# The experts' first block holds rows of the first four token tiles only; its gates go on at the output

### What is the reference?

```
def hier_moe(h, router_gw, router_gb, router_ew, router_eb, exp_w13, exp_w2):
    xt = h.reshape(B * T, D)                       # 640 rows of 1024
    lg = (xt @ router_gw + router_gb)              # 4 groups
    gsel = jnp.argmax(lg, axis=-1)
    le = (xt @ router_ew + router_eb).reshape(B * T, N_GROUPS, EXP_PER_GROUP)
    le_sel = jnp.take_along_axis(le, gsel[:, None, None], axis=1)[:, 0]
    pe = jax.nn.softmax(le_sel, axis=-1)
    topv, topi = lax.top_k(pe, TOP_K_IN_GROUP)     # 2 of 4 experts
    ...
    hid = jnp.einsum('nd,edf->nef', xt, exp_w13)   # 1024 -> 2*256
    a, bgl = jnp.split(hid, 2, axis=-1)
    act = jax.nn.silu(a) * bgl * gate[:, :, None]
    out = jnp.einsum('nef,efd->nd', act, exp_w2)   # 256 -> 1024
    return out.reshape(B, T, D)

def block(x, mod, ...):
    h = rmsnorm(x, norm1_g) * (1.0 + scale1) + shift1
    mix, new_lru, new_gla = mixer(h, ...)          # RG-LRU and gated linear attention, then w_out
    x = x + gate1 * mix
    h = rmsnorm(x, norm2_g) * (1.0 + scale2) + shift2
    x = x + gate2 * hier_moe(h, ...)
    return x, new_lru, new_gla
```

### What does the change do?

Block 0 now has 64 rows of the first expert of its wave and 64 of the shared one, all from tiles 0 to 3. Places 64 to 95 of these two experts move to the last 32 rows of blocks 1 and 2, and where an expert has fewer than 64 rows in the first four tiles, `fill_up` raises its count to 64, so that rows of the last tile get places behind. `early_block` writes the row numbers of block 0 while the last tile is routed, and a gather of its own reads them. ScalarE takes over both copies of the turned rows of blocks 0 and 1. The gate is multiplied in at a block's output (`add_rows`) and no longer in `activate`; the table of gates is built after `hidden(1)` rather than before it. The ring of first weights is refilled by another order: load 4 waits for block 1 and not for block 0. Also moved: two transposes and copies share one semaphore now (not shown), and a difference of modulation rows is formed an iteration earlier.

```diff
         block_cols = [0, 1, 2, 4, 5, 6, 7, 9, 10, 11, 14, 15, 12]
         load_cols = [0, 3, 1, 2, 4, 5, 6, 7, 9, 8, 10, 11, 14, 13, 15, 12]
         load_slot = [0, 1, 2, 3, 0, 2, 1, 3, 0, 2, 1, 3, 0, 1, 2, 3]
-        freed_by = [None] * 4 + [0, 1, 2, 2, 3, 4, 5, 6, 7, 8, 9, 9]
+        freed_by = [None] * 4 + [1, 1, 2, 2, 3, 4, 5, 6, 7, 8, 9, 9]
         load2_slot = [0, 1, 2, 3, 4, 0, 2, 1, 3, 4, 0, 2, 1, 3, 0, 4]
-        freed2_by = [None] * 5 + [0, 1, 2, 2, 3, 4, 5, 6, 7, 8, 9]
+        freed2_by = [None] * 5 + [1, 1, 2, 2, 3, 4, 5, 6, 7, 8, 9]
         NB = len(block_cols)
         W1 = 3
         W3 = 3
 
+        EARLY = 64
+        early_rows = slice(0, EARLY)
+
         def block_loads(u):
-            own, wave = block_cols[u], block_cols[u] // NG
-            return load_cols.index(own), load_cols.index(shared_col[wave]) if wave in shared_col else None
+
+            own, wave = load_cols.index(block_cols[u]), block_cols[u] // NG
+            if wave == 0:
+                a, d = load_cols.index(0), load_cols.index(shared_col[0])
+                return [a, a, d, d] if u == 0 else [own] * 3 + [a if u == 1 else d]
+            return [own] * 3 + [load_cols.index(shared_col[wave]) if wave in shared_col else own]
 
         sact = tmp[:, 10 * N + 2 * D:10 * N + 2 * D + 2 * DE].rearrange("p (b f) -> p b f", b=2)
         act_sb = vtok[:, DC * D:DC * D + 2 * DE].rearrange("p (b f) -> p b f", b=2)
...
                 e = expert_of(n)
                 if n == 4:
                     load2(n, e)
-                sp.wait_ge(hid, freed_by[n] + 1)
-                load13(n, e)
+                if n != 6:
+                    sp.wait_ge(hid, freed_by[n] + 1)
+                    load13(n, e)
+                if n == 5:
+                    sp.wait_ge(hid, freed_by[6] + 1)
+                    load13(6, expert_of(6))
                 if n > 4:
                     sp.wait_ge(y_done, 2 * (freed2_by[n] + 1))
                     load2(n, e)
...
 
 
 
+            def gather_early():
+
+                pool.indirect_dma_start(gx[:, 0, :], None, h2_d[0:NS, :], rows_at(slot_tok[:, 0:1]),
+                                        bounds_check=NS - 1, oob_is_err=False).then_inc(gx_in[0], 16)
+
             def gather(u):
                 b = u % 3
                 e = block_cols[u]
...
+                if u in (3, 10, 11):
                     pool.wait_ge(back_out[(u - 2) % 3], 16 * ((u - 2) // 3 + 1))
                 if u >= 3 + W1:
                     pool.wait_ge(normed, u - 3 - W1 + 1)
...
+            pool.wait_ge(early_routed, 1)
+            for i in range(2):
+                pool.wait_ge(h2_out[i], 16 * ST // 2)
+            gather_early()
             pool.wait_ge(routed, 1)
             for i in range(2):
                 pool.wait_ge(h2_out[i], 16 * ((NT - i + 1) // 2))
-            gather(0)
             gather(1)
             gather(2)
...
                 settle()
                 A(rt[:, 1, t:t + 1], st[:, 3, t:t + 1], ACT.Sqrt, bias=st[:, 0, t:t + 1], scale=1 / D).then_inc(roots, 1)
 
+            def take_x(u):
+
+                for half, turned, taken in ((0, first_turned, first_taken), (1, x_turned, x_taken)):
+                    act.wait_ge(turned, u + 1)
+                    A(xgT[:, u, 4 * half:4 * half + 4, :].rearrange("p k n -> p (k n)"), ps[:, 0, 512 * half:512 * half + 512],
+                      ACT.Copy).then_inc(taken, 1)
+
+            take_x(0)
             act.wait_ge(gready, 1)
             A(r4[:, 1, :, :], r4[:, 0, :, :], ACT.Exp).then_inc(gexp, 1)
             act.wait_ge(eready, 1)
@@ -1143,9 +1169,8 @@
                     act.wait_ge(act_ready, u - 1)
                 A(sact[:, u % 2, :], ms[:, u % 2, 0:DE], ACT.Silu).then_inc(silu, 1)
 
-            act.wait_ge(x_turned, 1)
-            A(xgT[:, 0, KD // 2:, :].rearrange("p k n -> p (k n)"), ps[:, 0, 512:D], ACT.Copy).then_inc(x_taken, 1)
             silu_of(0)
+            take_x(1)
 
             def row_roots(u):
 
...
                 if t == 1:
                     pe.wait_ge(summed, 1)
                     mm(ms[:, 1, 384:384 + NE], ones[:, :], csum[:, 0, :], start=True, stop=True, skip_group_check=True)
+                if t == NT - 1:
+                    pe.wait_ge(summed, 2)
+                    mm(ms[:, 1, 400:400 + NE], ones[:, :], csum[:, NT - 2, :], start=True, stop=True, skip_group_check=True)
...
                     mm(ps[:, 2, 0:3 * P], ident[:, :], sg0[:, 0:3, :].rearrange("p g v -> p (g v)"), start=True, stop=True,
                        skip_group_check=True)
 
-            keep_going(3)
+            keep_going(4)
             rank(NT - 1)
-            pe.wait_ge(summed, 2)
+            pe.wait_ge(summed, 3)
             mm(ps[:, 1, 512:512 + NE], ones[:, :], csum[:, NT - 1, :], start=True, stop=True, skip_group_check=True).then_inc(counted, 1)
-            table(NT - 1)
-            keep_going(6)
-
             def gates_by_place():
                 pe.wait_ge(gates_placed, 1)
                 for n in range(2 * NT):
...
                 for k in range(KD):
                     i = nc.tensor.transpose(ps[:, 0, k * P:(k + 1) * P], step_of(gx[:, u % 3, :], k), ident[:, :])
-                    if u == 0 and k == KD // 2 - 1:
+                    if u < 2 and k == KD // 2 - 1:
                         i.then_inc(first_turned, 1)
                 i.then_inc(x_turned, 1)
 
             def hidden(u, ks):
                 b = u % 2
-                if u == 0:
-                    pe.wait_ge(first_taken, 1)
+                if u < 2:
...
                 else:
                     pe.wait_ge(x_taken, u + 1)
-                own, shared = block_loads(u)
...
-                pe.wait_ge(e13_in[load_slot[own]], 16 * (own // 4 + 1))
-                if own == 2:
-                    pe.wait_ge(e13_head, 16)
-                if shared is not None:
-                    pe.wait_ge(e13_in[load_slot[shared]], 16 * (shared // 4 + 1))
+                loads = block_loads(u)
+                for n in sorted(set(loads)):
+                    pe.wait_ge(e13_in[load_slot[n]], 16 * (n // 4 + 1))
+                    if n == 2:
+                        pe.wait_ge(e13_head, 16)
                 if u >= 2:
                     pe.wait_ge(act_ready, u - 1)
                 for k in ks:
-                    if u == 0 and k == KD // 2:
...
 
             turn_x(0)
+            table(NT - 1)
             hidden(0, range(KD))
             turn_x(1)
-            gates_by_place()
             for u in range(NB):
 
                 if u + 1 < NB:
@@ -1647,6 +1670,8 @@
                     turn_x(u + 2)
                 if u + 1 < NB:
                     hidden(u + 1, range(KD // 2, KD))
+                if u == 0:
+                    gates_by_place()
                 output(u)
             pe.wait_ge(moe_done, 1)
             n_over = pe.value_load(eidi[0:1, NOV:NOV + 1], min_val=0, max_val=NOV)
@@ -1965,10 +1990,9 @@
...
@@ -2084,12 +2108,17 @@
                     dve.wait_ge(summed, 1)
                 if t == 0:
                     V.tensor_copy(csum[:, 0, :], r16[:, 2, 0, :]).then_inc(summed, 1)
-                elif t == NT - 1:
+                elif t >= NT - 2:
                     tt_(csum[:, t, :], csum[:, t - 1, :], r16[:, 2, t, :], ALU.add).then_inc(summed, 1)
                 else:
...
+
+            def early_ends(row):
+
+                return by_group(row)[:, ::NG - 1, :]
 
             def put(t):
 
@@ -2098,8 +2127,17 @@
                 link(tt_(oh_scr[:, :, t, :], r16[:, 0:2, t, :], rk, ALU.mult))
                 mine = rank.rearrange("p (i t) -> p t i", i=2)[:, t, :]
                 link(V.tensor_reduce(mine, oh_scr[:, :, t, :], AX.X, ALU.add))
+                if t == NT - 2:
+
+                    link(ts_(early_ends(lack), early_ends(ms[:, 1, 400:400 + NE]), -1.0 / P, EARLY / P, ALU.mult, ALU.add))
                 tt_(sel_a[:, :, t, :], place_rank[:, :].rearrange("p (a n) -> p a n", a=1).to_broadcast([P, 2, P]),
                     mine.rearrange("p (i a) -> p i a", a=1).to_broadcast([P, 2, P]), ALU.is_equal).then_inc(placed, 1)
+
+            def fill_up():
+
+                dve.wait_ge(summed, 2)
+                link(stt(early_ends(lack), early_ends(lack), 0.0, early_ends(in_wave[:, 0, :]), ALU.max, ALU.mult))
+                link(tt_(early_ends(csum[:, NT - 2, :]), early_ends(csum[:, NT - 2, :]), early_ends(lack), ALU.add))
 
             def gather_table(t):
...
             def fill_shared(wave, dst_rows, src_rows):
 
                 src = shared_col[wave]
+                if wave == 0:
+                    chain(V.tensor_copy(dst_rows(slice(CAP, P), 1), src_rows(slice(EARLY, CAP), 0)))
+                    return V.tensor_copy(dst_rows(slice(CAP, P), 2), src_rows(slice(EARLY, CAP), src))
                 for b, c in enumerate(block_cols[u] for u in range(NB) if block_cols[u] // NG == wave):
                     i = V.tensor_copy(dst_rows(slice(CAP, P), c), src_rows(slice(32 * b, 32 * b + 32), src))
```

(128 more changed lines are left out.)

### Where does the old version spend its time?

The page is one execution under the profiler, slowest core; times in us unless marked ns, Lnnn a source line. Parts: engine busy times, 40 slices in busy tenths (PEclk is TensorE's granted clock), DMA queues, the critical chain, the costliest instruction groups (busy, mean ns, idle before and its releaser), DMA issues.

```text
span 558.1 us, 7642 instructions
## 1 busy us (share of the span) xinstructions
PE 520.2 (93%) x2924; PEld 262.6 (47%) x2924; DVE 288.1 (52%) x629; ACT 193.5 (35%) x357; POOL 87.7 (16%) x100
## 2 busy tenths in 40 slices
PE   3899999999999999999999999987999999999980
PEld 2445545554443666555645555553534454333320
DVE  4521754949520393411153654557556656656661
ACT  6322279993321231243432211221000154334450
POOL 4000000000430211000000000004022255442423
PEclk9999999999999999999999999988999999999995
DMA  8997646104680960440004492469989999999521
GB/s 321 387 289 225 203 138 239 38 1 136 241 301 1 287 222 2 129 158 0 1 1 145 135 400 111 152 239 305 394 309 370 410 411 412 401 381 389 195 90 70
DMA packets 62327, 120.52 MB, mean 216 GB/s; under 512 B 11649, under 2 KB 29394, under 8 KB 60626
## 3 DMA queue, kind: packets, MB, share of 16 engines
q1 hardware_dynamic: 54088, 104.23, 52.6%
q0 software_dynamic: 8064, 15.75, 7.7%
q10 hardware_dynamic: 138, 0.04, 0.0%
HBM read 112.36 MB, written 21.27 MB: 239 GB/s over the span
## 4 chain that ended last, share of the span: by engine, by line
PE 58%; DVE 3%; DMA 2%; ACT 1%; issue 1%; POOL 0%; SPq 0%; POOLq 0%; ACTq 0%; DVEq 0%
PE ps L1499 12%; PE ms L1599 12%; PE ps L1212 11%; PE ps L1633 5%; PE ms L1595 5%; PE ps L1629 2%; PE ps L1572 2%; PE ms L1472 1%; PE ps L1613 1%; DMA sg<-in_state_gla_dram 1%; PE ps L1439 1%; DMA mixT<-h_rows,slot_tok 1%; PE ps L1429 1%; PE ps L1382 1%; PE ps L1463 1%
## 5 line engine op out<-in xcount | busy, mean ns | idle before, releaser
L1212 PE MATMUL ps<-r,wring 128*128 128x512 f32 (+1 forms) x512 | 143.5, 436 | 1.5 <-ACT mixT L998 0.9
L1212 PEld LDWEIGHTS ps<-r,wring 128*128 128x128 f32 x512 | 78.9, 191 | 67.3 <-issue 66.9
L1499 PE MATMUL ps<-wring,mixT 128*128 128x512 f32 x160 | 72.3, 598 | 0.3 <-DVE mixT L1996 0.3
L1599 PE MATMUL ms<-wring,tmp 128*32 128x512 f32 x288 | 66.3, 599 | 0.0
L772 POOL DMA_INDIRECT mixT<-h_rows,slot_tok x13 | 17.2, 1322 | 181.2 <-DVE slot_tok L2158 170.8
L1499 PEld LDWEIGHTS ps<-wring,mixT 128*128 128x128 f32 x160 | 29.2, 190 | 31.2 <-issue 31.2
L1286 PE MATMUL ps<-wring,r 128*128 128x512 f32 x80 | 35.6, 598 | 0.5 <-issue 0.5
L1144 ACT ACTIVATE tmp<-ms 128x256 f32<-128x256 f32 x13 | 5.0, 383 | 77.6 <-PE ms L1599 48.9
L1117 ACT ACTIVATE gd<-xres 128x512 f32<-128x512 f32 x10 | 6.3, 630 | 56.7 <-DVE xres L2035 56.7
L1286 PEld LDWEIGHTS ps<-wring,r 128*128 128x128 f32 x80 | 14.8, 190 | 19.9 <-issue 19.8
L1155 ACT ACTIVATE tmp<-xres 128x512 f32<-128x512 f32 x20 | 12.6, 630 | 33.2 <-DVE xres L2345 33.2
(11 more groups left out here) (380 smaller groups left out, 845.5 us busy)
## 6 DMA issues: line engine op xcount, KB each, us to landing
wring<-in_ada_w_dram SPq DMA_DIRECT2D x12, 2048.0 KB, 10.9
wring<-in_exp_w_dram SPq DMA_DIRECT2D x7, 2048.0 KB, 12.6
wring<-in_w_in_dram SPq DMA_DIRECT2D x16, 512.0 KB, 4.8
r<-in_exp_w_dram SPq DMA_DIRECT2D x4, 2048.0 KB, 13.1
wring<-in_exp_w_dram SPq DMA_DIRECT2D x8, 1024.0 KB, 7.0
tmp<-in_exp_w_dram SPq DMA_DIRECT2D x4, 2048.0 KB, 15.3
wring<-in_w_out_dram SPq DMA_DIRECT2D x2, 2048.0 KB, 12.2
vtok<-in_exp_w_dram SPq DMA_DIRECT2D x4, 1024.0 KB, 11.3
```

The costliest lines, as they stand in the source:

```text
L1212: i = mm(d, lhsT, r, start=first, stop=last)
L1499: i = mm(product(f"mx{t}")[:, half * 512:(half + 1) * 512], mixT[:, k, t * P:(t + 1) * P], w[:, k, :], start=(k == 0), stop=(k == KD - 1))
L1599: i = mm(ms[r:r + 32, b, :], xgT[:, b, k, r:r + 32], w[:, k, :], start=(k == 0), stop=(k == KD - 1), skip_group_check=True)
```

### How long did it take before?

| | |
|---|---|
| time, median of 3 | 560.46 us (560.26 to 561.13) |
| span of the profiled execution | 558.1 us |
| TensorE busy | 520.2 us, 93% |
| VectorE busy | 288.1 us, 52% |
| ScalarE busy | 193.5 us, 35% |
| GpSimd busy | 87.7 us, 16% |
| share of TensorE in the chain that ended last | 58% |
| moved by DMA | 120.52 MB, mean 216 GB/s |

### Faster or slower?

Change in run time: +1.6%.

| | before | changed |
|---|---|---|
| time, median | 560.36 us (560.20 to 561.13) | 569.83 us (569.76 to 569.86) |
| ratio | | 1.0163, 95% interval 1.0148 to 1.0177 |
| span of the profiled execution | 558.1 us | 568.0 us |
| bytes moved by DMA | 120.52 MB | 120.52 MB |
| TensorE busy | 520.2 us | 519.7 us |

The kernel is 9.5 us slower. Its work is the same; it waits more.

A forecast was written before the change was run, and what follows sets the result against it. The prediction took TensorE, without gaps from block 0's first product to the last, as the bound. From 560.5 us it took off 6.4 for the earlier start and added 1.0 for the hole: about 555.1 us, range 552.8 to 559.0.

The forecast's parts named there:

- Start of block 0: Routing's end, before block 0: first product at about 379.3 us instead of 385.69, 6.4 us earlier, with its gather landing at 376.5.
- The product of 8.38 us keeps its length.: Block 0's product on TensorE: claimed to take 8.38 us as before, so no gain or loss was counted.
- Hole before block 1: Between block 0's product and block 1's: block 1's gather may land up to 2.4 us late; 1.0 us was taken.
- From block 0's first product to the last one TensorE has no gap that counts.: TensorE across all blocks: the change is worth the earlier start of block 0, less any hole opening behind it.
- no stall is likely there: Before block 3's product: load 4 issued about 17 us ahead, against a landing of 13.9 us, at most 17.5.
- The late release: Load 4 waits for block 1: no cost in the sum; it and load 5 can fill DMA's hole at 404 to 408 us.
- overflow block: Behind the other blocks: padding to 64 places pushes last-tile rows past capacity; over 12 us more, about 568 us.
- the gates applied at the output: Gates built later on VectorE: claimed to delay only block 0's rows; the 2.15 us gate table only changes places.

### Why was the prediction wrong?

It forecast 555.1 us, the kernel took 569.8, against 560.4 before. The main cause of the outcome is that a load of expert weights for block 10 (load 13 of the first weights, counted from 0) came 8.7 us late, at a point where TensorE had never waited before. Block 10's product started at 511.2 us and not at 503.7, and ran 2.2 us longer on the slowed clock. Together these are 9.7 us, and the kernel lost 9.5. The load was late because eight of its sixteen parts were: they landed 21.6 to 23.5 us after the issue, the other eight after 8.1 to 10.2 us.

- Start of block 0. The prediction had its first product 6.4 us earlier; it was 4.7 us. The gather was taken at the 4.4 us of the kernel before. It took 7.0 us; it now runs beside the last tile's store and two weight loads, which is the likely reason and was not tested.
- "The product of 8.38 us keeps its length." It took 7.1 us. Before, it followed 2.7 us of waiting and ran in part at the lower level of the clock (granted 0.50 from 386 to 388 us); now the clock stayed at 1.00. This 1.3 us was a gain that the sum didn't have.
- Hole before block 1. The prediction named up to 2.4 us and set one microsecond aside. TensorE stood idle for 2.6 us, and the granted clock then fell from the upper level (2.4 GHz) towards the lower (1.2 GHz), to 0.59 and 0.55 from 392 to 396 us, so half of block 1's product took 5.34 us instead of 3.57. Of 4.7 and 1.3 us, 1.2 were left at block 3. Even with no later loss the kernel would have gained 1.2 us and not 5.4.
- "From block 0's first product to the last one TensorE has no gap that counts." This is the step that failed: TensorE waited 8.7 us for the weights of block 10. The one check behind it, "no stall is likely there", held the issue of load 4, the first weights that now wait for block 1, against their use in block 3, and there it was right: block 3 didn't wait. But the DMA queues are full (share 1.01 to 1.03) from 425 us until past 500, and nothing looked at the loads behind. Most loads are issued three blocks ahead of their use; load 4 went out at 394.3 us for a product at 421.2. Load 13 is freed by block 8 and read by block 10. It had 15 us, took 12.5, and so had 2.6 us to spare; the load behind it had 2.4.
- The late release was priced at nothing. It leaves the DMA queues idle for most of the 8 us between 396 and 404 us (share 0.44 and 0.03, before 1.00), and that comes out of everything behind. With only the release made late in the kernel before, and nothing else changed, it took 568.7 us against 559.7. So the release alone would have been enough. But it isn't what holds the changed kernel back: with the release and the order of its loads as before, the kernel still took 568.2 us, against 559.4 before beside it.
- A term that was not in the sum. The change also deals the rows of every expert to other places of its blocks: an expert's first 64 rows fill places 0 to 63, so with more than 64 rows all its empty places lie behind them, where before they lay spread over places 0 to 95. With the release and the order of the loads as before, GpSimd's new wait taken out and TensorE held back, the kernel still took 567.6 us, with a wait of 5.6 us for the same load, of which eight parts landed 8.3 to 8.7 us after the issue and eight after 15.8 to 20.5. In the trace the last block's store keeps all sixteen DMA engines busy before (share 0.92 to 1.04) and half of them after (0.54 to 0.58). The rows that half of the engines carry in excess delay those engines' part of each weight load, and a load is there only with its slowest part. This explanation rests on the traces and on elimination; the new places were not run alone.
- The Trainium skill, "DMA: Bandwidth & Descriptors", section "Why a DMA increments its semaphore by 16 and not by 1", says that a DMA runs on up to 16 engines which finish independently and that only all 16 together mean that the data is there. The traces agree: the sixteen parts of the load for block 10 landed within 4.4 us before and over 15.3 us in the changed kernel, and TensorE's product began after the last.
- The slower end that was named, an overflow block, didn't come: 1280 rows and 120.52 MB moved in both. A slow outcome got a chance of 0.10, for a mechanism that had nothing to do with the one that came.
- What held: nothing shows a cost of the gates applied at the output. VectorE was busy 287.5 us after and 288.1 us before, and TensorE waited for none of them.

Two causes are each enough here, the hole in the queues and the uneven rows, and their losses don't add: late release alone 9.1 us, everything else without it 7.9 us (567.6 against 559.7), all together 9.5 us. They look different in the load for block 10. With the late release alone all its parts were late, the first after 11.5 us. In the changed kernel the first came after 8.1 us, as before, and only eight were late, as one would expect of the uneven rows. Behind both stands one fact, the 2.6 us that this load had to spare while DMA was full.

### What carries over to other kernels?

When an engine shows no waits and the DMA share beside it is at 1.0, list each load's landing against its first use before moving anything: any delay beyond the smallest of these margins is paid in full, and that margin need not be near the change. Here it lay some 100 us behind. Time that full queues lose once is lost for all that follows, so a buffer freed one block later must be paid for with a transfer that can go out in its stead. And the order of rows in a gather is a choice of which DMA engines work: spread empty places over all of them. When a load comes late, look at its sixteen parts: late from the first one on, or late in half of them only, are two different causes.

### What did the runs show of the hardware?

- One and the same indirect store kept all sixteen DMA engines busy when its rows stood spread over the places (share 0.92 to 1.04), and only half of them for 0.9 us when the empty places stood together (0.54 to 0.58). The two stores of the last block took 2.0 us for 112 rows and 2.0 us for 96.
- The sixteen parts of one 2 MB load landed 8.1 to 12.5 us after its issue in the kernel before. With the rows at the new places eight landed after 8.1 to 10.2 us and eight after 21.6 to 23.5.
- The DMA share, a mean over the engines, doesn't show this while the queues are full: 1.01 to 1.03 in both kernels from 425 to 500 us. The landing times do, 13.9 us in the median before and 20.2 after.
- Two microseconds of additional TensorE work changed the time from 568.2 to 567.6 us, within the intervals of both: some 100 us ahead of the stall it was free.
